# A decoder block whose expert weights stream through a ring: the projection, the kept chunks and the last stage in other places

## What was changed

- Front: the token transposes stand ahead of those of the parameters, of which only norm_mix is transposed before them. The last tile's product with w_o finishes one column half ahead of the other, and h is summed by halves.
- The first expert's gather multiplies the fp32 rows of h by a selection matrix that holds the row's rstd, in place of 48 products with three bf16 parts; the parts of the second tile are made later.
- Three w_gate chunks are kept instead of two, and they belong to experts 13, 14 and 16. Experts 13 to 20 are written out.
- w_ple_proj is loaded after the chunks of expert 15; the projection's transposes, its products and the sum with b_down are spread over experts 15 to 20, one piece for each, and the sums start with the first expert's combine.
- The branch is taken ahead of the last expert, which now stands in each of its sides together with the tail.
- `gate_low` is on VectorE alone, whole chunks at a time, the first one ahead of the experts' sum; ScalarE makes the first high part ahead of scaling the last expert's result. TensorE has 16 more filling matmuls (`pe_stay_warm`) around the ranking.

```diff
-        def gate_low(eng, ops, c, tiles, done):
-
-            eng.wait_ge(s["pg_high"], c + 1)
-            cols = slice(tiles[0] * D, (tiles[-1] + 1) * D)
-            ops.tensor_tensor(gate_part(c, 1)[:, cols], ring_low[:, c, cols], gate_part(c, 0)[:, cols],
-                              ALU.subtract).then_inc(s[done], 1)
+        def gate_low(dve, c):
+
+            dve.wait_ge(s["pg_high"], c + 1)
+            nc.vector.tensor_tensor(gate_part(c, 1), ring_low[:, c, :], gate_part(c, 0),
+                                    ALU.subtract).then_inc(s["pg_low"], 1)
...
+        MID, MID_END, PLE_AT = 13, 20, 16
+        kept_gate = {MID: [(0, 2, hnT[:].rearrange("p k t -> p (k t)")), (2, 2, reg_b[:, 0:2048])],
+                     MID + 1: [(0, 2, reg_d[:, 0:2048]), (2, 1, reg_f[:, 512:1536]), (3, 1, wide[:, 7168:8192])],
+                     MID + 3: [(0, 4, reg_e[:, 0:4096])]}
...
+            with eng.Fori(0, (MID - done) // 2) as pair:
+                body(pair * 2 + done, pair * 2 + done, 1)
+                body(pair * 2 + (done + 1), pair * 2 + (done + 1), 0)
+            for e in range(MID, MID_END + 1):
+                middle(e)
+            late = late or body
+            with eng.Fori(0, (E - 2 - MID_END) // 2) as pair:
+                late(pair * 2 + (MID_END + 1), pair * 2 + (MID_END + 1), 1)
+                late(pair * 2 + (MID_END + 2), pair * 2 + (MID_END + 2), 0)
+
+        def finish_passes(eng, body, last, tail, between=None, straight=None):
 
             eng.wait_ge(s["flag_ready"], 1)
             n = eng.value_load(flag[0:1, 0:1], min_val=0, max_val=T)
             with eng.If(n > SLOTS):
+                last()
                 with eng.Fori(0, E) as e:
                     for chunk in range(1, CHUNKS):
                         body(e * (CHUNKS - 1) + (E + chunk - 1), e, chunk)
-                if end:
-                    end()
+                if between:
+                    between()
+                tail()
             with eng.Else():
-                pass
+                if straight:
+                    straight()
+                else:
+                    last()
+                    tail()
...
+            sp.dma_start(params_in[0:KD, :], norm_mix[0].rearrange("(c p) -> c p", p=P)).then_inc(mix_dma, 16)
...
-            sp.wait_ge(s["wo_tiles"], 1)
-            sp.dma_start(w_proj_sb, w_ple_proj[0].rearrange("(k p) n -> p k n", p=P)).then_inc(proj_dma, 16)
-            places_free = {E - 2: [("bias_ready", 1), ("cum_parts", 3), ("wo_done", NT)],
-                           E - 1: [("wo_done", NT)]}
...
+            places_free = [(MID + 1, 1, "cum_parts", 3), (MID + 1, 0, "bias_ready", 1), (MID + 3, 0, "wo_done", WO_DONE),
+                           (MID + 1, 2, "wo_done", WO_DONE), (MID, 0, "logits_done", NT), (MID, 1, "parts_ready", NT)]
+            for e, n, done, count in places_free:
+                first_tile, tiles, place = kept_gate[e][n]
+                sp.wait_ge(s[done], count)
+                c, r = divmod(first_tile, GROUP)
+                rows = w_gate[0, e, c * ROWS:(c + 1) * ROWS, :].rearrange("(p k) n -> p k n", p=P)
+                sp.dma_start(place.rearrange("p (k n) -> p k n", n=D), rows[:, r:r + tiles, :]
+                             ).then_inc(kept_dma, 16)
+            with sp.Fori(1, MID) as i:
                 load_chunks(sp, i, i)
-            for i in kept_gate:
-                load_chunks(sp, i, i, kept_chunks[i])
-            overflow(sp, lambda i, e, chunk: load_chunks(sp, i, e),
-                     lambda: sp.wait_ge(s["chunk_used"], E * CHUNKS * RING))
+            for i in range(MID, PLE_AT + 1):
+                load_chunks(sp, i, i, kept_chunks.get(i, 0))
+                if i == MID + 2:
+                    sp.dma_start(w_proj_sb, w_ple_proj[0].rearrange("(k p) n -> p k n", p=P)).then_inc(proj_dma, 16)
+            with sp.Fori(PLE_AT + 1, E) as i:
+                load_chunks(sp, i, i)
+            finish_passes(sp, lambda i, e, chunk: load_chunks(sp, i, e), lambda: None, lambda: None,
+                          lambda: sp.wait_ge(s["chunk_used"], E * CHUNKS * RING))
...
+            pe.wait_ge(mix_dma, 16)
+            nc.tensor.transpose(bank[0][:, 0:KD], params_in[0:KD, :], ident[0:KD, 0:KD]).then_inc(s["gains_turned"], 1)
+
+            def turn_params():
+                pe.wait_ge(params_dma, 16 * N_PARAM)
...
             turn_tokens(rows_in, 4, "normed", 1, "x_turned")
+            turn_params()
...
+            def ple_project(t, n):
+
+                pe.wait_ge(s["pT_ready"], 1)
+                pe.wait_ge(proj_dma, 16)
+                for k in range(KP):
+                    last = nc.tensor.matmul(bank_x[:, :], pT[:, k, t * P:(t + 1) * P],
                                             w_proj_sb[:, k, n * HALF:(n + 1) * HALF], start=k == 0, stop=k == KP - 1)
-                return last
-
-            ple_steps = [(n, k) for n in range(2) for k in range(KP)]
+                last.then_inc(s["proj_done"], 1)
+
+            def down_bias(t, n):
+
+                pe.wait_ge(bdown_dma, 16)
+                nc.tensor.matmul(acc_bank[t][n][:, :], gatesT[:, t * P:(t + 1) * P],
+                                 b_down_sb[:, n * HALF:(n + 1) * HALF], start=False, stop=True, skip_group_check=True)
...
             project_out(0, range(4)).then_inc(s["wo_done"], 1)
-            pe.wait_ge(p_dma, 16)
-            for k in range(KP):
-                for t in range(NT):
-                    last = nc.tensor.transpose(bank[3][:, k * T + t * P:k * T + (t + 1) * P],
-                                               p_sb[:, t, k * P:(k + 1) * P], ident[:])
-            last.then_inc(s["pple_turned"], 1)
             project_out(1, range(2))
             for half in range(2):
                 turn_rows(0, half, "h_mid", half + 1)
-            project_out(1, (2,)).then_inc(s["wo_tiles"], 1)
+            project_out(1, (2,))
             pe.wait_ge(router_dma, 32)
             route_logits(0, 0)
             route_logits(0, 1)
-            project_out(1, (3,)).then_inc(s["wo_done"], 1)
+            for n in range(2):
+                out_product(1, KD - 2, n)
+                out_product(1, KD - 1, n).then_inc(s["wo_done"], 1)
             turn_rows(1, 0, "h_mid", 3)
             turn_rows(1, 1, "h_mid", 4)
             route_logits(1, 0)
             route_logits(1, 1)
-            pe.wait_ge(s["pT_ready"], 1)
-            pe.wait_ge(proj_dma, 16)
-            ple_project(0, ple_steps[:2])
+            pe_stay_warm(10)
 
             pe.wait_ge(s["routed_ready"], 2)
             nc.tensor.matmul(bank[2][:, 0:E], before_b[:], routed[:, 0, :], start=True, stop=True)
@@ -839,29 +871,25 @@
                 last = nc.tensor.matmul(bank[2][0:1, 2 * E:3 * E], ones_b[:, 0:1], routed[:, t, :], start=t == 0,
                                         stop=t == NT - 1)
             last.then_inc(s["rank_done"], 1)
-            ple_project(0, ple_steps[2:]).then_inc(s["proj_done"], 1)
+            pe_stay_warm(6)
...
+            def gather_rows():
+
+                pe.wait_ge(s["sel_scaled"], 1)
+                for k in range(KD):
+                    for t in range(NT):
+                        last = nc.tensor.matmul(bank_x[:, k * SLOTS:(k + 1) * SLOTS], h[:, t, features(k)],
+                                                sel_rstd[:, t, :], start=t == 0, stop=t == NT - 1)
+                last.then_inc(s["first_rows"], 1)
 
             def first_pass():
-                pe.wait_ge(s["parts_ready"], 2)
-                pe_gather(pe, 0, 0).then_inc(s["first_rows"], 1)
-                ple_project(1, ple_steps[:1])
-                pe.wait_ge(s["ple_ready"], 1)
+                gather_rows()
+                pe.wait_ge(s["sel_ready"], 1)
...
+                pe.wait_ge(s["gatesT_ready"], 1)
+                pe.wait_ge(s["flag_ready"], 1)
+                pe_expand(pe, 1, 1, 0)
+                pe_expand(pe, 1, 1, 1)
+                pe_combine(pe, 0, 0, True)
...
+            def middle(e):
+                b = e % 2
+                pe_expand(pe, e, b, 0, kept_gate.get(e, ()), e)
+                if e == PLE_AT - 1:
+                    turn_ple()
+                elif PLE_AT <= e < PLE_AT + 4:
+                    ple_project(*divmod(e - PLE_AT, 2))
+                pe_expand(pe, e, b, 1, before=e)
+                pe_combine(pe, e - 1, 1 - b)
+                if PLE_AT < e <= PLE_AT + 4:
+                    down_bias(*divmod(e - PLE_AT - 1, 2))
+                if e == PLE_AT - 1:
+                    pe.wait_ge(s["pT_ready"], 1)
+                elif PLE_AT <= e < PLE_AT + 4:
+                    pe.wait_ge(s["ple_ready"], e - PLE_AT + 1)
+                gather(e + 1, e + 1, 1 - b)
+                pe_turn(pe, e)
+                pe_down(pe, e, e + 2)
...
+            finish_passes(pe, further, last_one, tail)
...
             def gate_high(c):
                 act.wait_ge(pgate_dma[c], 16)
```

(143 more changed lines are left out.)

223 lines of the change are left out of this document (76 added, 147 removed).

## What the kernel has to compute

```python
xn = rmsnorm(h, norm_mix)
q, k, v, f_logit, conv_in, g_attn, g_conv = split(xn @ w_in)
A = forgetting_attention(q, k, v, log_sigmoid(f_logit + b_forget)) @ w_attn_out
C = conformer_conv(conv_in, ...) @ w_conv_out
h = h + (sigmoid(g_attn) * A + sigmoid(g_conv) * C) @ w_o
# experts: top 4 of 32, softmax over the four
xn = rmsnorm(h, norm_ffn)
for each expert e, for its tokens:
    g = minimum(xn @ w_gate[e] + b_gate[e], 7.0)
    u = clip(xn @ w_up[e] + b_up[e], -7.0, 7.0)
    y = ((u + 1) * g * sigmoid(1.702 * g)) @ w_down[e] + b_down[e]
h = h + sum of the four y, weighted
# per-layer embedding
h = h + sigmoid(rmsnorm(h, norm_ple) @ w_ple_gate) * (p @ w_ple_proj)
out = rmsnorm(h, norm_final)
```

## Where the time went without the edit

| | us |
|---|---|
| median of 3 runs | 1190.28 (1187.55 to 1190.87) |
| the profiled execution | 1188.16, its span 1186.0 |
| TensorE busy with matmuls | 1086.0 (92%) |
| VectorE, ScalarE, GpSimd busy | 289.4, 168.5, 24.3 |
| the chain that ended last | DMA 54%, PE 41%, DVE 2%, issue 1% |
| waits of the gate and up products (L332) | 57.9, of which 54.7 for the w_up DMA |

### Its profile

The page is one execution under the profiler, slowest core; times in us unless marked ns, Lnnn a source line. Parts: engine busy times, 40 slices in busy tenths (PEclk is TensorE's granted clock), DMA queues, the critical chain, the costliest instruction groups (busy, mean ns, idle before and its releaser), DMA issues.

```text
span 1186.0 us, 15708 instructions
## 1 busy us (share of the span) xinstructions
PE 1086.0 (92%) x6598; PEld 509.8 (43%) x6598; DVE 289.4 (24%) x584; ACT 168.5 (14%) x337; POOL 24.3 (2%) x39
## 2 busy tenths in 40 slices
PE   8999999999999888888888888888888888889987
PEld 6987785433433333333333333333333333333336
DVE  5986244511111111111111111111111111111136
ACT  5412221200110000000000000000000000000133
POOL 2000000000000000000000000000000000000031
PEclk9999999999999999999999999999999999999998
DMA  9774362799999999999999999999999999999950
GB/s 299 246 273 162 130 248 83 287 396 424 429 428 429 429 428 429 428 429 427 430 427 430 426 431 427 429 428 429 429 429 428 428 429 427 430 427 429 427 246 36
DMA packets 52671, 439.62 MB, mean 371 GB/s; under 512 B 5003, under 2 KB 23971, under 8 KB 27556
## 3 DMA queue, kind: packets, MB, share of 16 engines
q1 hardware_dynamic: 52356, 438.19, 88.9%
q10 hardware_dynamic: 288, 1.05, 0.2%
HBM read 438.17 MB, written 1.05 MB: 370 GB/s over the span
## 4 chain that ended last, share of the span: by engine, by line
DMA 54%; PE 41%; DVE 2%; issue 1%; ACT 1%; SPq 0%; POOL 0%; POOLq 0%; DVEq 0%
DMA ring_low<-in_w_up 54%; PE bank L332 16%; PE bank L659 10%; PE bank L353 4%; PE bank L760 2%; PE bank L780 2%; PE bank L299 1%; PE bank L363 1%; PE bank L927 1%; PE bank L690 1%; DMA reg_c<-in_conv_w 1%; PE bank L340 0%; PE bank L714 0%; ACT wide L421 0%; PE bank L857 0%
## 5 line engine op out<-in xcount | busy, mean ns | idle before, releaser
L332 PE MATMUL bank<-ring_low,wide 128*64 128x512 f32 x2016 | 455.5, 596 | 57.9 <-DMA ring_low<-in_w_up 54.7
L332 PEld LDWEIGHTS bank<-ring_low,wide 128*64 128x64 f32 x2016 | 137.9, 136 | 356.4 <-issue 235.8
L353 PE MATMUL bank<-ring_high,wide 128*64 128x512 f32 x1024 | 226.8, 595 | 21.3 <-ACT wide L421 21.3
L353 PEld LDWEIGHTS bank<-ring_high,wide 128*64 128x64 f32 x1024 | 70.7, 137 | 155.9 <-issue 127.9
L398 DVE TENSOR_SCALAR wide<-bank 128x512 f32<-128x512 f32 x32 | 22.1, 691 | 462.4 <-PE bank L332 462.4
L402 DVE TENSOR_SCALAR wide<-bank 128x512 f32<-128x512 f32 x32 | 22.1, 691 | 226.6 <-PE bank L332 226.6
L659 PE MATMUL bank<-hnT,ring_low 128*128 128x256 f32 x288 | 64.4, 382 | 0.8 <-DVE hnT L1182 0.8
L299 PEld LDWEIGHTS bank<-sel,wide 128*128 128x128 bf16 x1536 | 53.7, 118 | 24.8 <-issue 24.8
L363 PE MATMUL bank<-wide 64*128 64x512 f32 x256 | 63.9, 616 | 0.0
L415 ACT ACTIVATE wide<-bank 128x256 f32<-128x256 bf16 x32 | 12.3, 383 | 357.2 <-PE bank L309 357.2
L659 PEld LDWEIGHTS bank<-hnT,ring_low 128*128 128x128 f32 x288 | 54.0, 190 | 9.0 <-DVE hnT L1182 1.2
(11 more groups left out here) (230 smaller groups left out, 694.0 us busy)
## 6 DMA issues: line engine op xcount, KB each, us to landing
ring_high<-in_w_down SPq DMA_DIRECT2D x64, 2048.0 KB, 21.8
ring_low<-in_w_up SPq DMA_DIRECT2D x64, 2048.0 KB, 25.6
ring_low<-in_w_gate SPq DMA_DIRECT2D x62, 2048.0 KB, 24.4
ring_low<-in_w_in SPq DMA_DIRECT2D x18, 1024.0 KB, 8.9
wide<-in_w_o SPq DMA_DIRECT2D x2, 2048.0 KB, 13.2
ring_low<-in_w_ple_gate SPq DMA_DIRECT2D x4, 1024.0 KB, 17.4
ring_low<-in_w_attn_out SPq DMA_DIRECT2D x1, 2048.0 KB, 7.9
ring_low<-in_w_conv_out SPq DMA_DIRECT2D x1, 2048.0 KB, 9.0
```

The costliest lines, as they stand in the source:

```text
L332: last = nc.tensor.matmul(dst[n * 64:(n + 1) * 64, :], xT[:, GROUP * c + kk, :], at[:, col + n * HALF:col + (n + 1) * HALF], start=False, ...
L353: last = nc.tensor.matmul(bank_y[n * 64:(n + 1) * 64, :], hT[:, k % 4, (k // 4) * 64:(k // 4 + 1) * 64], ring_slot(slot)[:, kk * D + n * H ...
```

## A guess before measuring

TensorE was taken to bound the kernel up to the first experts, the weight stream from about 350 us. Stream 8.7 us plus tail 6.3 made 15, taken as 13.5: 1176.8 us, range 1170.5 to 1184.

## On the chip

Change in run time: -0.87%.

| | before | after |
|---|---|---|
| median, us | 1190.57 (1187.55 to 1190.98, 4 runs) | 1180.39 (1179.84 to 1180.85, 4 runs) |
| ratio of the times | | 0.9913, 95% interval 0.9897 to 0.9930 |
| profiled execution, us, and its span | 1188.16, 1186.0 | 1180.85, 1179.1 |
| GpSimd busy, us | 24.3 | 12.1 |
| the chain that ended last | DMA 54%, PE 41% | PE 53%, DMA 44% |

The changed kernel is faster by 10.2 us (0.9%). The two profiled executions are 7.3 us apart, and their spans 6.9; the rest, about 3 us, is there because the profiled execution of the kernel before is one of its fastest. The traces place the 6.9 us; the 3 us stand in no trace.

The account below looks back on a forecast made before the run.

Parts of the forecast that it names:

- the last stage: Tail: from the experts' sum to the gate product's fifth slice, 11.7 us instead of 18, so 6.3 us less.
- the stream of the weights: Expert weight loads: full 4 to 5 us earlier, and TensorE's 4 us lateness at the last expert gone; together 8.7 us.
- the front: Start of the kernel: token transposes, put ahead of the parameters, would come 2.8 us sooner.
- the gather: Ahead of the first gather: the normalise and bf16 parts leave the chain, saving about 2.4 us.
- the third kept chunk and w_ple_proj in the full stream come out even: Weight stream: the extra 2 MB kept falls partly into the idle queue, 1 MB of w_ple_proj enters the full stream; roughly even.
- the projection and bias products fit into the slack of 3 us for each expert: Middle experts: these products fit into TensorE's 3 us of slack per expert.
- the 4 us by which TensorE was late at the last expert disappear: Last expert: with kept chunks spent mid-stream, the stream paces TensorE to the end, and its 4 us lateness disappears.
- last deduction: Whole kernel: some of the 15 us sum usually meets a new wait, so 13.5 us was taken.

## Review

### Why the prediction was right, and where it was wrong

The forecast was 1176.8 us, with 1170.5 to 1184 as the range: a gain of 13.5 us. Measured were 1180.39 us and a gain of 10.2 (0.9%). The sign and the range held; the sum did not come about as forecast. Of 15 us, 6.3 were put on the last stage and 8.7 on the stream of the weights. In the traces the last stage gave 7.4 us and the stretch up to the experts' sum lost 0.5. About 3 of the 10.2 us stand in no trace, because the profiled execution of the kernel before was a fast one. So the number came out nearer than its parts, and that was in part luck.

**The main cause of the gain is the last stage, but it could not give its gain alone.** From the experts' sum to the fifth slice of the gate product it took 17.95 us before and 10.44 after. With the whole new last stage alone in the kernel before, the stretch was 10.43 us, yet the time fell by only 3.7 us, to 1186.64: the new stage has TensorE's branch ahead of the last expert, and its stall made the stretch ahead of the sum 2.8 us longer. The other 6.3 us, from 1186.64 to 1180.39, came with the rest of the change on top. How they divide between the front, the order of the stream and the spread-out products, no run shows; the fp32 gather, which is among them, cost 2.9.

Three pieces make the shorter stretch. GpSimd's subtractions: with them put back in the changed kernel the stretch was 14.25 us, and with them taken out alone from the kernel before it was 14.91, so 3.0 to 3.8 us. TensorE's branch, which no longer stands in the tail: put back there, 12.73 us, so 2.3. The rest, 1.4 to 2.2 us by difference, is put down to the first high and low part being ready ahead; that one was not run by itself. The prediction had the mechanism right and counted 11.7 us for the stretch, 1.3 too many.

**The first step that failed is the front: that the projection, with the token transposes put first, would run 2.8 us sooner.** It did start 2.5 us sooner (12.08 instead of 14.58 us), but at 39.5 us only 0.5 were left. ScalarE makes the high parts of the weight blocks and also empties the first block's PSUM bank, in program order. Its high part of the fifth block waits for that block's DMA and starts at 24.29 us (before 24.38), so the bank is emptied from 26.11 us (before 26.20), and TensorE stalls for it from 25.20 to 26.78. The chain of before shows only TensorE there; with its later start it needed the bank only after it was free. This is read from the traces, no run changed ScalarE's order.

How much the new front gains depends on the execution that it is held against. The 288 products behind the first two blocks start at 40.01 us in the trace of the kernel before, at 40.51 in that kernel with only the low parts moved to VectorE, and at 42.95 in it with only the new last stage, where the granted clock was 0.50 from 10 to 20 us. All three have the old front. In the five traces with the new front they start at 39.50 to 39.74 us, also in the two where the granted clock was 0.50 from 14 to 16 us: a slow start there only fills the wait for the bank. So the new front takes some 3.3 us off a slow start, and only 0.5 off the one in the trace of before. That the missing 3 us of the gain lie here is likely, but not shown.

**The second is the gather: that the subtraction and the bf16 parts leave the chain and save about 2.4 us.** They did leave it, but the gather's own price was never put in the sum: 7.46 us against 1.76. One fp32 weight load of a column slice with a step of four elements took 329 ns, one without a step (the router's product) 192, one of the bf16 gather 118. The Trainium skill, "Advanced Engine Details and Errata" (SBUF Cachelines), has lines of 16 bytes and a penalty when each access is on another line; four fp32 elements are 16 bytes, and the trace agrees by 329 ns against 192. Behind this gather the granted clock fell to 1.2 GHz for some 7 us, and the first product took 2.3 us more. With the bf16 gather put back the clock stayed at 2.4 GHz, the landings were 5.6 us sooner, and the kernel took 1177.5 us. Where the prediction had the stream full 4 to 5 us earlier, the first chunk of expert 1 was ordered 3.6 us later than in the trace of before, and the landings came 1.5 us later.

**That the third kept chunk and w_ple_proj in the full stream come out even** left out 2.4 us in the kernel's favour (one 2 MB chunk less in the full stream, 1 MB of w_ple_proj more); but 3.2 us were lost between experts 12 and 21, with the DMA engines full all the time. That is open. That the projection and bias products fit into the slack of 3 us for each expert held, with nothing to spare: the experts with both took 29.4 us.

**That the 4 us by which TensorE was late at the last expert disappear** failed on the branch. The prediction took the branch out of the tail and did not put its price where it went: 3.25 us of stall ahead of the last expert, and 1.4 us of slow clock. TensorE was 2.2 us late for the last w_up chunk in the changed kernel and about 4 with the bf16 gather. With the bf16 gather and TensorE's branch ahead of expert 29 it waited for that chunk again, and the kernel took 1173.85 us. So the branch's place alone was worth 3.7 us there.

The prediction's last deduction, 1.5 us because some of a gain "usually meets a new wait", had no row behind it. The waits had places: the PSUM bank in the front, the gather and the branch.

### What to carry to other kernels

When a stage is taken out of the critical chain, price what stands in its place from the nearest row of the same shape, operand step and type: the fp32 gather was 5.7 us dearer than the bf16 one, and from the sum with the mixers to the first gate product the kernel needed 15.6 us with it and 12.1 without. A branch that leaves the tail goes somewhere: put it where the engine has slack for several microseconds, not one expert ahead of the end. And after moving work ahead in an engine's queue, look at what the in-order neighbours wait for at that time; the next bound may lie only tenths of a microsecond behind. One trace is one execution: with the same front, three traces here differ by 2.9 us at the projection, more than most single steps of the change are worth.

### What the runs showed of the hardware

- The granted clock can fall behind matmuls that fill every microsecond of the records: behind the fp32 gather, with one record of 64 columns every 238 ns and weight loads of 329 ns, it went to 0.50 at about 222.5 us. The same place with the bf16 gather stayed at 1.00.
- VectorE's fp32 subtraction of a 128x1024 half chunk took 3.40 and 3.42 us while GpSimd did the same operation, and 1.21 us when GpSimd was done.
- TensorE's branch cost 2.5 to 3.3 us of idle time in every one of the eight kernels, in the tail or ahead of an expert, and also where the side taken was empty (2.63 us in the kernel before). Behind stalls of 3.25, 3.13 and 2.78 us the next gate product took 8.23, 8.56 and 8.53 us, behind one of 2.58 us the usual 6.87.
- Kernels differ in their spread. The kernel before spread over 5.4 us in 17 runs; with only the low parts or only the last stage changed it spread over 4.5 and 5.4 (10 and 9 runs), the changed kernel with the branch behind the last expert over 3.7 (8 runs), with GpSimd's share put back over 3.5 (4 runs). The changed kernel spread over 1.0 us and the fastest one over 0.4 (4 runs each). In the kernels with the wide spread the longer executions mostly have the lower mean granted clock (1193.44 us at 0.989, 1188.05 at 0.993). The three traces with the old front differ by 2.9 us already at the projection; the rest of the cause was not looked for.
